# Order of work in the mixer of a mixer-plus-MoE layer, gathers two groups ahead, and LN2's bias on VectorE

## The chip, the cores and the metric
One Trainium2 chip, all eight cores, one launch. Each core computes 2048 of the 16384 tokens (a quarter of one of the two sequences) and talks to no other. The metric is the time of the slowest core in device microseconds.

## The reference
The layer maps x (2, 8192, 1024), float32, to the same shape; D is 1024.

```
x = LN(x)
h = x @ W_in + b_in                                  # D_IN = 2560
a = a_val * sigmoid(a_gate); a = causal depthwise conv, 31 taps, 512 channels
a = silu(LN(a));  s = b_gate * conv3(c_gate * v)
x = LN1(alpha * x + concat(a, s) @ W_out + b_out)
r = alpha * x + MoE(x)       # top 1 of 4 groups, then top 2 of its 4 experts, D_EXPERT = 256
x = LN2(r + sigmoid(r @ W_pg + b_pg) * (p @ W_pp))
```

## The kernel before
All orders are written out by hand, per engine, with semaphores; a program of one engine runs strictly in order. The work has three stages.

**Mixer (L299 to L1046).** 2048 tokens are four tiles `tt` of 512. A tile goes through eight slots `sl`. `proj(tt, sl)` (L350) is the input projection of slot `sl`: two blocks of 128 channels in slots 0 to 3 (value and gate of the 31-tap group), three in slots 4 to 7. ScalarE's `side` (L510) evacuates one of them; VectorE makes the gated product in `glu` (L622, slots 0 to 3) or the whole short convolution in `short` (L656 to L670, slots 4 to 7). SyncE moves each gated block within SBUF to the layout G (L1014), from which `conv` (L373) computes the 31 taps on TensorE. Its result Y gets its statistics (`ystat`, L677), is normalised (`ynorm`, L531), transposed (`ctr`, L383) and passed through SiLU (`swish`, L539). `outp` (L394) is the output projection of 128 tokens j; `resid` (L687 to L696) adds the residual and takes statistics, GpSimd makes the reciprocal root (L893, L895), `norm` (L701, L703) ends LN1. Then ScalarE casts x1 to bf16 (`hicast`, L546), VectorE takes the rest (`low`, L710), TensorE transposes both (`split`, L402, L407), ScalarE copies them (L555), and `logits` (L416, L420) are the router's. `choose_a`, `rank`, `choose_b`, `rank_over` and `choose_c` (L716 to L802) find experts, weights and slot numbers; GpSimd scatters the bf16 rows (L922) and two weights per token (L925, L929) to DRAM.

The loop runs over `tt` from 0 to 5. In step tt, tile tt is projected and convolved (convolution in slots 4 to 7); tile tt-1 is normalised, output-projected (slots 2 to 4), and goes through the logits (slots 4 to 7); tile tt-2 goes through choose_a, b, c in slots 0, 1, 2 and is scattered in slots 3 and 4. `plan` gives the PSUM banks 0 to 5 to the jobs in turn, so a job waits until the job six places ahead of it in the list was read.

SyncE's queue loads x (`xs_load`, L973), the residual R (L1005), tables, fills the slot array in DRAM with zeros (L1028, 6 MB), stores x1 (L1038). GpSimd's queue loads W_in and W_out and copies thirteen of the sixteen experts' weights from fp32 to bf16 within DRAM (`weights_in`, L1282, one per two slots); experts 0 to 2 are loaded as fp32 directly (L1267, L1274).

**Experts (L1049 to L1371).** Sixteen experts: rows are loaded (L1321), transposed (L1119), gate and up (L1143), down (L1164), results stored to y_spill.

**Last stage (L1505 to L1668).** Sixteen groups g of 128 tokens, in a software pipeline over t. GpSimd gathers y (L1634), VectorE adds alpha x1 (L1598), ScalarE casts and copies (L1557, L1563), TensorE computes r @ W_pg and p @ W_pp (L1533, L1540), ScalarE the tanh (L1572), VectorE the product and sum (L1609, L1615), ScalarE the squares and the normalisation (L1579, L1586), GpSimd the root (L1640 to L1646), VectorE multiplies by g (L1624), GpSimd adds b (L1651), SyncE stores (L1667). GpSimd in step t: gather t, root of group t-5, addition of b to group t-7. Each waits in order:

```
g = t
if g < 16:
    if g >= 8:
        q.wait_ge(s["act"], at("act", ("on", g - 8)))
    q.indirect_dma_start(out=yr[:, g % 8, :], ...)
...
g = t - 7
if 0 <= g < 16:
    q.wait_ge(s["dve"], at("dve", ("og", g)))
    q.tensor_tensor(ob[:, g % 3, :], ob[:, g % 3, :], bc_b2, ALU.add)
```

## Time and profile before

| | us |
|---|---|
| three runs, median (lowest, highest) | 984.22 (980.85, 985.22) |
| profiled execution, its own time | 985.06 |
| its span on the slowest core (core 1) | 983.4 |
| spans of all cores | 943.6 to 983.4, granted clock 0.821 to 0.833 |
| busy: TensorE, VectorE, ScalarE, GpSimd | 625.9, 462.1, 304.1, 205.2 |

Times of the profile are microseconds from the span's start on core 1, the slowest. A busy time is the sum of an engine's instructions. A wait is put down to the event that ended it. The granted clock is the share of TensorE's full clock (2.4 GHz) that the chip granted over a stretch; the lower level is 1.2 GHz. The mixer lasts from 0 to 552 us, the experts to 773, the last stage to 983. The start of one instruction to the start of the next, with no wait between them, is what a step costs its engine.

### The profile page before, as it was taken

What the parts mean: (1) busy time and instruction counts of PE and PEld (TensorE: products, weight loads), DVE (VectorE), ACT (ScalarE), POOL (GpSimd) and SP (SyncE); (2) the same over time, 40 slices, a digit from 0 to 9 for tenths busy, and PEclk for the clock granted to TensorE, in tenths of its full rate; (3) what the DMA queues carried; (4) which work ended last, traced back from release to release, by engine and by line L of the source; (5) the groups of instructions that cost most, each with busy time, mean ns of one, the idle gap of its engine ahead of it and who ended that gap; (6) DMA issues with size and microseconds to landing.
All of it is one profiled execution on the core that took longest, in us unless ns stands there. A gap on an engine that the chain in (4) does not pass through costs nothing.

```text
span 983.4 us, 13139 instructions; the slowest of 8 cores (943.6 to 983.4 us)
## 1 busy us (share of the span) xinstructions
PE 625.9 (64%) x3969; PEld 320.4 (33%) x3969; DVE 462.1 (47%) x936; ACT 304.1 (31%) x422; POOL 205.2 (21%) x285
## 2 busy tenths in 40 slices
PE   0545679994879769678230169975889396545670
PEld 0222344462335434343120135443344142112220
DVE  0556445974578346867625023321334243423463
ACT  1511135243413530342220123222121256334362
POOL 1323002201043003311331300000000203223257
PEclk9977779997998979798655579987989789677695
DMA  8793995996066966598483659499784843243222
GB/s 172 154 169 69 248 275 95 205 121 186 11 132 89 144 126 111 93 121 178 110 175 93 116 157 265 126 279 213 210 284 111 253 161 89 82 129 109 84 98 115
DMA packets 49744, 146.52 MB, mean 149 GB/s; under 512 B 14974, under 2 KB 17550, under 8 KB 48790
## 3 DMA queue, kind: packets, MB, share of 16 engines
q1 hardware_dynamic: 40774, 96.84, 34.0%
q0 software_dynamic: 8896, 48.78, 30.3%
q8 instruction: 36, 0.59, 0.3%
q14 instruction: 38, 0.31, 0.1%
HBM read 139.56 MB, written 60.53 MB: 203 GB/s over the span
## 4 chain that ended last, share of the span: by engine, by line
PE 34%; DMA 24%; DVE 16%; issue 10%; ACT 6%; POOL 5%; SPq 4%; DVEq 1%; POOLq 1%; ACTq 0%
PE pb L350 11%; DMA arena<-y_spill,dst_i 7%; PE pb L1143 6%; DMA arena<-xslot_spill 5%; PE pb L1164 5%; DMA xslot_spill<-arena,dst_i 4%; PE pb L373 3%; DMA arena<-arena 3%; POOL arena L1651 2%; PE pb L1533 2%; DMA pps<-pp 2%; DVE arena L687 2%; DMA arena<-cw_spill 2%; DVE arena L691 1%; DMA arena<-rows 1%
## 5 line engine op out<-in xcount | busy, mean ns | idle before, releaser
L350 PE MATMUL pb<-arena 128*128 128x512 bf16 x640 | 164.9, 419 | 43.7 <-DVE arena L622 20.7
L350 PEld LDWEIGHTS pb<-arena 128*128 128x128 bf16 x640 | 65.3, 105 | 131.9 <-issue 76.2
L1143 PE MATMUL pb<-arena 128*128 128x416 bf16 x512 | 94.8, 344 | 0.0
L1533 PE MATMUL pb<-arena 128*128 128x512 bf16 x256 | 73.9, 440 | 0.0
L1230 DVE TENSOR_TENSOR arena<-pb,arena 128x416 f32<-128x416 f32 x32 | 18.9, 590 | 107.9 <-DMA arena<-cw_spill 61.0
L1598 DVE SCALAR_TENSOR_TENSOR arena<-arena 128x1024 f32<-128x1024 f32 x16 | 19.6, 1225 | 99.6 <-DMA arena<-y_spill,dst_i 93.9
L1164 PE MATMUL pb<-arena 128*128 128x512 bf16 (+1 forms) x256 | 63.3, 402 | 2.1 <-DVE arena L1208 2.0
L1143 PEld LDWEIGHTS pb<-arena 128*128 128x128 bf16 x512 | 50.4, 99 | 42.5 <-issue 3.7
L394 PE MATMUL pb<-arena 128*128 128x512 bf16 x256 | 62.1, 386 | 1.7 <-DVE t L764 1.7
L1540 PE MATMUL pb<-arena 128*128 128x512 bf16 x64 | 23.9, 463 | 57.5 <-DVE arena L1609 57.5
L1651 POOL TENSOR_TENSOR arena<-arena 128x1024 f32<-128x1024 f32 x16 | 39.3, 2461 | 79.5 <-DVE arena L1624 79.2
L510 ACT ACTIVATE arena<-pb,pps 128x512 f32<-128x512 f32 x32 | 21.9, 685 | 105.9 <-PE pb L350 101.4
L373 PE MATMUL pb<-arena 128*128 128x128 bf16 x576 | 45.2, 225 | 4.3 <-DVE arena L670 3.2
L622 DVE SCALAR_TENSOR_TENSOR arena<-pb,pps,arena 128x512 bf16<-128x512 f32 x16 | 12.0, 749 | 68.8 <-ACT arena L510 53.5
L1119 PE MATMUL pb<-idb,arena 128*128 128x128 bf16 x192 | 18.7, 256 | 40.0 <-DMA arena<-xslot_spill 32.5
L546 ACT CAST arena<-arena 128x1024 bf16<-128x1024 f32 x16 | 16.9, 1053 | 88.4 <-DMA xslot_spill<-arena,dst_i 78.9
L1175 ACT COPY arena<-pb 128x1024 bf16<-128x1024 bf16 x24 | 24.3, 1012 | 56.8 <-PE pb L1119 56.8
L710 DVE TENSOR_TENSOR arena<-arena 128x1024 bf16<-128x1024 f32 x16 | 19.5, 1221 | 43.7 <-ACT arena L546 43.7
L1533 PEld LDWEIGHTS pb<-arena 128*128 128x128 bf16 x256 | 27.8, 111 | 37.5 <-issue 18.9
L555 ACT COPY arena<-pb 128x1024 bf16<-128x1024 bf16 x32 | 31.3, 1019 | 25.3 <-PE pb L402 17.6
L1634 POOL DMA_INDIRECT arena<-y_spill,dst_i x16 | 16.1, 1006 | 110.1 <-PE pb L1508 106.6
L402 PE MATMUL pb<-idb,arena 128*128 128x128 bf16 x128 | 12.2, 252 | 39.6 <-ACT arena L546 24.4
(237 smaller groups left out, 1088.6 us busy)
## 6 DMA issues: line engine op xcount, KB each, us to landing
we_spill<-w_e POOLq DMA_DIRECT2D x13, 1536.0 KB, 20.3
arena<-we_spill SPq DMA_DIRECT2D x39, 512.0 KB, 12.9
arena<-xs SPq DMA_DIRECT2D x32, 512.0 KB, 17.1
y_spill<-arena SPq DMA_DIRECT2D x24, 512.0 KB, 11.1
x_spill<-arena SPq DMA_DIRECT2D x16, 512.0 KB, 7.5
arena<-x_spill SPq DMA_DIRECT2D x16, 512.0 KB, 5.4
out<-arena SPq DMA_DIRECT2D x16, 512.0 KB, 2.8
xslot_spill<-arena SPq DMA_DIRECT2D x1, 6144.0 KB, 39.9
```

What stands on the lines that cost most here:

```text
L350: i_ = pe.matmul(b[:, :], slab[sl][:, dc, k * 128:(k + 1) * 128], xnT[:, dc, :], start=dc == 0, stop=dc == 7)
L373: pe.matmul(o, G[:, blk, j:j + 128], Tm[:, blk, j, :], start=j == 0, stop=False)
L394: pe.matmul(b[:, :], catT[:, c, j * 128:(j + 1) * 128], wo[:, c, hs], start=c == 0, stop=False)
L510: a.activation(sgv[:, n % 2, :], bank_of["p", tt, sl, 1][:], f, bias=ppc(col)).then_inc(s["act"], up("act", ("emptied", ("p", tt, sl, 1))))
L555: a.copy(dst, bank_of[k, tt, j][:].bitcast(BF16).rearrange("p (c t) -> p c t", c=8)).then_inc(s["act"], up("act", ("emptied", (k, tt, j))))
L687: done(v.scalar_tensor_tensor(r1, r1, mv_in[:, g, 0:1], bc_ag, ALU.subtract, ALU.mult))
L1143: i_ = pe.matmul(banks[k][:, 0:WN], wgu[:, n % 5, u, dc, fc * 128:(fc + 1) * 128], xT[:, gi % 2, dc, cols], start=dc == 0, stop=dc == 7)
L1164: i_ = pe.matmul(banks[half_of[x_, h]][0:m, :], hid[:, n2 % 6, fc, off:off + m], wdn[:, n2 % 8, fc, h * 512:(h + 1) * 512], start=k == 0, ...
L1175: a.copy(xT[:, gi % 2, :, o:o + 128], banks[7][:].bitcast(BF16).rearrange("p (c t) -> p c t", c=8)).then_inc(s["act"], up("act", ("xT", x_)))
L1533: pe.matmul(bg[:, :], rT[:, k, dc, :], wpg[:, dc, hs], start=dc == 0, stop=False)
L1540: i_ = pe.matmul(banks[6 + h][:, :], pT[:, k, kc, :], wpp[:, kc, hs], start=kc == 0, stop=kc == 1)
L1651: q.tensor_tensor(ob[:, g % 3, :], ob[:, g % 3, :], bc_b2, ALU.add).then_inc(s["pool"], up("pool", ("ob", g)))
```

## The change
**Mixer.** The loop runs over five steps, not six. The convolution of block i is in slot i+2 instead of i+4. `outp(tt-1, sl)` is in slots 0 to 3, `resid` too, `norm` in slots 1 to 4, `low` and `hicast` in slots 2 to 5, the transposes and logits in slots 3 to 5. choose_a of tile tt-1 is in slot 6 of the same step, choose_b in slot 7, choose_c in slot 0 of the next step. `ystat`, `ynorm` and `ctr` of tile tt are in its own slots 6 and 7, `swish` in slot 0 of the next. All eight transposes of the next tile's x stand together in slot 7. The four scatters of rows stand together in slot 0, ahead of the eight scatters of weights; `resid` gets its own statistics buffers. On SyncE the loads of the next tile's x and the tables of step 0 are issued behind the moves of G, R is loaded in slot 6 of its own tile, x1 stored in slots 1 to 4. At the start, identity and per-channel table come first, and the third slab of W_in behind the halo's root. Twelve experts are copied (4 to 15), from step 1 on; experts 0 to 3 are loaded as fp32.

**Last stage.** Ten buffers for y instead of eight (the cast rows rb move to free space behind them); three gathers at t = 0, then gather t+2 in step t, waiting from g = 10 on for `on` of g-10. b is added on VectorE behind the multiplication by g, and the store of out waits for VectorE.

The diff, cut to its core:

```diff
-COPIED = tuple(range(3, 16))
+COPIED = tuple(range(4, 16))
@@ pe_1
-            for tt in range(6):
-                cur, prv, old = tt < 4, 1 <= tt < 5, 2 <= tt
+            for tt in range(5):
+                cur, prv = tt < 4, tt >= 1
                 for sl in range(8):
-                    if prv and sl == 4:
-                        outp(tt - 1, 3)
                     if cur:
                         proj(tt, sl)
-                    ...
+                    if prv and sl < 4:
+                        outp(tt - 1, sl)
+                    if cur and 2 <= sl <= 5:
+                        conv(tt, sl - 2)
+                    if prv and sl == 3:
+                        split(tt - 1, 0)
+                    if prv and sl == 4:
+                        split(tt - 1, 1)
+                        logits(tt - 1, 0)
+                        split(tt - 1, 2)
+                        logits(tt - 1, 1)
+                    if prv and sl == 5:
+                        split(tt - 1, 3)
+                        logits(tt - 1, 2)
+                        logits(tt - 1, 3)
+                    if cur and sl == 7:
+                        if tt < 3:
+                            xtr(tt + 1, range(8))
+                        if prv:
+                            rank(tt - 1)
+                        ctr(tt)
+                    if sl == 0 and tt >= 2:
                         rank_over(tt - 2)
+            rank(3)
+            rank_over(3)
@@ act_1
+                    if prv and sl == 0:
+                        swish(tt - 1)
+                    if prv and 2 <= sl <= 5:
+                        hicast(tt - 1, sl - 2)
                     if cur:
                         side(tt, sl)
                     if cur and tt < 3 and 1 <= sl <= 4:
                         xcast(tt + 1, sl - 1)
...
+                    if prv and sl == 7:
+                        tanhs(tt - 1)
+                    if cur and sl == 7:
+                        ynorm(tt)
+                        if tt < 3:
+                            xev(tt + 1, range(8))
@@ dve_1
                     if cur and sl < 4:
                         glu(tt, sl)
...
+                    if prv and sl < 4:
+                        resid(tt - 1, sl)
+                    if cur and sl < 4 and tt < 3:
+                        xstat(tt + 1, sl)
...
+                    if prv and sl == 0 and tt >= 2:
                         choose_c(tt - 2)
+                    if prv and 1 <= sl <= 4:
+                        norm(tt - 1, sl - 1)
+                    if prv and 2 <= sl <= 5:
+                        low(tt - 1, sl - 2)
+                    if cur and sl == 6:
+                        ystat(tt)
...
                     if prv and sl == 6:
+                        choose_a(tt - 1)
                     if cur and sl >= 4:
                         short(tt, sl - 4)
+                    if prv and sl == 7:
+                        choose_b(tt - 1)
+            choose_c(3)
@@ pool_1
-                    if prv and 2 <= sl <= 4:
-                        for j in ((0,), (1,), (2, 3))[sl - 2]:
+                    if prv and sl < 4:
+                        g = (tt - 1) * 4 + sl
+                        q.wait_ge(s["dve"], at("dve", ("mv1", g)))
+                        power(("rs1", g), mv1[:, g, 1:2], rs1[:, g:g + 1])
...
+                    if tt >= 2 and sl == 0:
+                        for j in range(4):
+                            scatter(tt - 2, j)
+                        for j in range(4):
+                            scatter_w(tt - 2, j)
                     weights_in(q, tt, sl)
@@ sp_1
+                    if tt == 0 and sl < 4:
+                        if sl == 0:
+                            for j in range(4):
+                                sp.wait_ge(s["act"], at("act", ("xcb", 0, j)))
+                        xs_load(1, sl)
@@ dve_l
+                    v.wait_ge(s["dve"], at("dve", ("og", g)))
+                    v.tensor_tensor(ob[:, g % 3, :], ob[:, g % 3, :], bc_b2, ALU.add).then_inc(
+                        s["dve"], up("dve", ("ob", g)))
@@ pool_l
-                g = t
-                if g < 16:
-                    if g >= 8:
-                        q.wait_ge(s["act"], at("act", ("on", g - 8)))
+                for g in range(3) if t == 0 else (t + 2,):
+                    if g >= 16:
+                        continue
+                    if g >= 10:
+                        q.wait_ge(s["act"], at("act", ("on", g - 10)))
...
-                g = t - 7
-                if 0 <= g < 16:
-                    q.wait_ge(s["dve"], at("dve", ("og", g)))
-                    q.tensor_tensor(ob[:, g % 3, :], ob[:, g % 3, :], bc_b2, ALU.add).then_inc(
-                        s["pool"], up("pool", ("ob", g)))
```

## Rows read from the trace of the kernel before

**Rows 1.** Busy time in two stretches: PE, PEld, DVE, ACT, POOL, clock, DMA share, GB/s
```profile
254.00:359.00 105.00, 82.09 (x588) 43.56 (x586) 67.44 (x160) 35.71 (x45) 23.67 (x36) 0.89 0.65 104
773.00:983.00 210.00, 112.10 (x511) 45.09 (x510) 82.81 (x113) 91.22 (x129) 77.31 (x80) 0.75 0.38 120
```

**Rows 2.** Chain of waits, last stage, one turn: start, duration, what
```profile
853.88 1.24 DVE arena L1598
...
859.10 2.34 POOL arena L1651
861.59 7.38 DMA arena<-y_spill,dst_i
```

**Rows 3.** Chain of waits, last stage, first gate matmuls
```profile
789.15 3.41 PE pb L1533 x8
...
796.96 1.73 PE pb L1533 x8
...
802.68 1.73 PE pb L1533 x8
```

**Rows 4.** Timeline of VectorE in the mixer: start, duration, instruction, wait before it
```profile
164.30 1.26 DVE L687 SCALAR_TENSOR_TENSOR arena<-arena,mv_in 128x1024 f32<-128x1024 f32 x1
...
168.80 0.75 DVE L622 SCALAR_TENSOR_TENSOR arena<-pb,pps,arena 128x512 bf16<-128x512 f32 x1
...
170.97 1.26 DVE L687 SCALAR_TENSOR_TENSOR arena<-arena,mv_in 128x1024 f32<-128x1024 f32 x1
...
182.51 1.20 DVE L710 TENSOR_TENSOR arena<-arena 128x1024 bf16<-128x1024 f32 x1
183.62 1.28 DVE L701 SCALAR_TENSOR_TENSOR arena<-arena,mv 128x1024 f32<-128x1024 f32 x1
...
186.28 1.28 DVE L687 SCALAR_TENSOR_TENSOR arena<-arena,mv_in 128x1024 f32<-128x1024 f32 x1
...
429.91 0.75 DVE L656 SCALAR_TENSOR_TENSOR arena<-pb,pps,arena 128x512 f32<-128x512 f32 x1 [0.35 <-ACT arena L510]
...
435.11 2.47 DVE L677 BATCH_NORM_STATS2 sty<-arena 128x6 f32<-128x512 f32 x4 [0.77 <-ACT arena L525]
...
437.98 0.21 DVE L716 COPY lgx<-pb 128x80 f32<-128x80 f32 x1
...
447.33 0.26 DVE L755 TENSOR_TENSOR tb<-pb,cum 128x96 f32<-128x96 f32 x1 [0.17 <-PE pb L383]
...
450.84 0.17 DVE L764 TENSOR_SCALAR t<-t 128x16 f32<-128x16 f32 x1 [1.62 <-ACT t L562]
...
455.22 0.16 DVE L789 TENSOR_TENSOR t<-pb,cumv 128x4 f32<-128x4 f32 x1 [0.17 <-DVE comb L782]
...
458.05 1.28 DVE L687 SCALAR_TENSOR_TENSOR arena<-arena,mv_in 128x1024 f32<-128x1024 f32 x1 [0.18 <-DVE dst_i L802]
```

**Rows 5.** Chain of waits, the start of tile 3's residual
```profile
370.46 1.30 DVE arena L687
```

**Rows 6.** What L546 waited for; landing of L922; timeline of VectorE, last router choice
```profile
  DMA xslot_spill<-arena,dst_i: 78.9, 5
...
DMA to landing us min/median/max: 2.9/5.1/13.6
...
516.40 0.24 DVE L716 COPY lgx<-pb 128x80 f32<-128x80 f32 x1 [2.93 <-PE pb L420]
```

**Rows 7.** Timeline of tile 0: VectorE, then SyncE's queue
```profile
78.77 0.75 DVE L622 SCALAR_TENSOR_TENSOR arena<-pb,pps,arena 128x512 bf16<-128x512 f32 x1 [15.35 <-DMA arena<-arena]
...
95.58 26.83 SPq L1028 DMA_DIRECT2D xslot_spill<-arena  x1
```

**Rows 8.** DMA issues: KB each, median us to landing
```profile
arena<-w_e POOLq DMA_DIRECT2D x9, 512.0 KB, 22.2
```

**Rows 9.** Timeline of GpSimd in tile 0
```profile
57.02 4.93 POOL L900 TENSOR_TENSOR nb_in<-mv_in,rs_in 128x1 f32<-128x1 f32 x1
```

More of the change, by code:

```diff
@@ L1021, in sp_1 @@
                                 s["ld_con"], up("ld_con", 0, 16))
-                    if tt == 0 and sl == 5:
+                    if prv and 1 <= sl <= 4:
+                        j = sl - 1
+                        sp.wait_ge(s["dve"], at("dve", ("x1", tt - 1, j)))
+                        g = (tt - 1) * 4 + j
+                        sp.dma_start(out=x1_dram[g * 128:(g + 1) * 128, :], in_=R[:, j, :]).then_inc(
+                            s["st_x1%d" % j], up("st_x1%d" % j, tt - 1, 16))
+                    if tt == 0 and sl == 6:
                         sp.wait_ge(s["dve"], at("dve", "zero"))
```

235 lines of the change are left out of this document (83 added, 152 removed).

## The prediction

> **What bounds the kernel now.** I read the granted clocks first (0.82 on all cores, so no core is disturbed), then busy time by stretch. There are three stages: the mixer and router (0 to 552 us, four tiles), the experts (552 to 773), and the last stage, sixteen groups of 128 tokens (773 to 983). The reader is to see in [rows 1] that no engine fills its stretch: in tile 2 TensorE is busy 82.1 of 105 us and VectorE 67.4; in the last stage VectorE is busy 82.8, ScalarE 91.2 and TensorE 112.1 of 210. So both stages are set by waits, and by the chain of waits I look for which.
>
> In the last stage the chain is a loop [rows 2]: the gathered y lands, VectorE adds x1 (L1598, 1.24 us), multiplies an older group by the gain, GpSimd adds b to that (L1651, 2.34 us), and only then issues the next gather, which takes 7.4 us. One turn is 861.59 + 7.38 - 853.88 = 15.1 us. Eight gathers (groups 8 to 15) go round it. Where the data were there (groups 0 to 5, all gathered at the start), TensorE set the pace: two halves each 802.68 - 796.96 = 5.7 us [rows 3].
>
> In the mixer the starts of the first residual step (L687) of each tile lie, for tiles 1, 3 and the drain, at 164.3, 370.5 and 458.1 [rows 4, 5]: two periods of 103.1 us in the mean, and one of 87.6. The gaps in it are TensorE waiting for the router's choice, ScalarE waiting for scatters of the tile before (L546, five waits, 78.9 us, [rows 6]), and slots where TensorE alone is full.
>
> **The change, part by part.**
>
> *Last stage.* Gathers go three ahead at once and then two groups ahead; ten buffers instead of eight; b is added on VectorE. The loop through L1651 and the gather is cut: gather t+2 now waits for the square sum of group t-6 only, four turns deep. What is late next: VectorE's turn, which today is 82.8/16 = 5.2 us of busy time, plus one more 128x1024 fp32 operation of 1.24 us (as L1598 in [rows 2]), so 6.4; ScalarE 91.2/16 = 5.7; TensorE 5.7 from [rows 3]. I take 6.8 us a group, the VectorE turn and 0.4 for semaphore gaps. The load of x1 has three buffers and is issued behind the store of out; its landing must stay within one such turn, or the period becomes the mean of the two. The first gate matmul starts at 789.15 [rows 3], the last group's is done at 789.15 + 16 x 6.8 = 898. Behind it: tanh, product, sum, squares, three small GpSimd operations, normalise, gain, b, store, about 12 us from durations of 0.6 to 1.3 us each and a store of 2.8. End at 910 instead of 983.4: 73 us less. Bounds: 5.7 a group gives 91 less; 8.6 (the second rival) 44 less.
>
> *Mixer, first tile.* The loads of x for the next tile and the tables are moved behind the small moves of G in SP's queue. Today the third gated product waits 15.4 us for a 34 KB move issued behind them [rows 7]. And the convolution of blocks 0 and 1 (four blocks of 0.77 us each) now fills slots 2 and 3, where TensorE idles. VectorE would be through tile 0 some 25 us earlier. But the zero fill still stands in SP's queue: its issue lasts from 95.6 to 122.4, and the residual's loads (L1005) are issued behind it, today after four more x loads of 2.5 us, then at once, at about 122. The fill itself lands some 15 us after its issue ends, the loads behind it a little later, so the first L687 can start at about 140, not 164.3: 24 us. Bounds: 20 (landing 4 us later) to 38 (if the fill starts 14 us earlier).
>
> *Mixer, tile period.* All of VectorE's work of a tile, in its own order, from the distances in [rows 4]: residual 168.80 - 164.30 = 4.5, gated product and the next tile's statistics 170.97 - 168.80 = 2.2, low part 183.62 - 182.51 = 1.1, norm 186.28 - 183.62 = 2.7: 10.5 x 4 = 42. Short convolution 4.4 (429.91 to 434.34) x 4 = 17.6. Statistics of Y 2.9, choose_a 447.33 - 437.98 = 9.4, choose_b 7.9 less its wait for the tanh of 1.6 and 0.5 around it, both hidden in the new place, = 5.8, choose_c 2.8: 20.9. Sum 80.5 us; TensorE's same tile is 82 at today's granted 0.89 [rows 1]. New bubbles by the new order: ScalarE now casts x1 (1.05 us) ahead of the activation (0.7) that the gated product needs, 2.0 us in slot 2 and 0.8 in slots 3 and 4 each; slot 5, where projection 5 waits for banks that the short convolution of slot 4 frees, 4.7; the tile's end, where the eight transposes wait for both last short convolutions, because choose_a stands ahead of them, 4.5. That is 12.8, so 93 us for tile 2; tile 1 has no choose_c (90), tile 3 no next tile's statistics and transposes (84). So L687 starts at 140, 230, 323 and 407 instead of 458: 51 us. Bounds: 80.5 a tile (VectorE's and about TensorE's sum) gives 77 less, today's 103 gives 24 less.
>
> The twelve scatters of a tile now stand together on GpSimd in slot 0, 1.24 us each, 15 us; behind them queue the reciprocal root of block 1, which its norm needs about 2 us later than it comes, and the expert copies. That costs nothing in the tiles; without that cover it is 2 to 5 us a tile. In SP's queue the store of x1 now goes behind the moves of G of the next slot, whose convolution is two slots away: hidden.
>
> *Drain.* Today from 458.05 to the last router choice at 516.40 [rows 4, 6] 58.4 us, with waits for scatters in it. After: residual and choose_c 7.3, residual and norm 7.2, twice all three 16.6, norm and low 3.8, low 1.1, transposes to logits 4.2, and 3.6 for block 1's root behind the scatters: 44, so 14 less. From there on (choice 18 us, twelve scatters 15 us) the same work in the same order.
>
> I take 7 us back from the mixer for denser DMA: twelve expert copies instead of thirteen, but in 267 us of tiles instead of 330. It is an estimate.
>
> *Experts.* Expert 3 is no longer copied ahead but loaded as fp32 by GpSimd at the stage's start, 3 x 512 KB with a landing of 22 us [rows 8], ahead of p. It is wanted some 24 us behind the first expert, so it doesn't stop TensorE itself, but it shares the engines with the first rows: +4. Bounds: -5 to +22.
>
> *Sum*, against this execution's own 985.1 us (span 983.4 and 1.7 around it; the median of the three runs is 984.2, within 0.1%): 985.1 - 51 - 14 + 7 + 4 - 73 = 858.
>
> **One more thing weighed.** In [rows 9] a GpSimd operation on 128x1 elements took 4.93 us where VectorE ran a multiplication as long (L636, 4.96 us each); like ones on GpSimd take 0.2 us elsewhere. With b moved to VectorE, VectorE is busy 6.4 of 6.8 us, so GpSimd finds fewer gaps; that is the second rival. The Trainium skill says (SBUF - State Buffer, Who interferes with whom) that the two engines share one pair of ports as an exclusive lock and that whoever comes second waits out the whole instruction; the trace agrees with it in 4.93 us. By that rule the move both frees GpSimd of its 2.34 us and puts each of its four remaining steps behind a VectorE operation.
>
> **Rivals.**
> 1. *The mixer gives nothing but the drain and the first tile.* DMA or the in-order ScalarE takes the place of the waits removed and the period stays at 103. For it: DMA's share is 0.65 already in tile 2 [rows 1]. Against: VectorE's and TensorE's sums of 80 to 82 leave 20 us free. Time: 858 + 27 = 885, and with the first tile's 24 lost too 909.
> 2. *GpSimd is locked out in the last stage.* Its turn of three small operations and a gather issue, each behind one VectorE operation: 4 x 1.24 + 2.6 + 1.1 = 8.6 us. For it: [rows 9]. Against: gathers run ahead and need it only once in four turns. Time: 858 + 16 x 1.8 = 887.
> 3. *TensorE stays at 1.2 GHz in the last stage.* Its mean grant there is 0.75 [rows 1]. At the low level eight matmuls take 3.41 instead of 1.73 [rows 3]; a group some 10.5. Time: 858 + 16 x 3.7 = 917. Against: it was at the full level within 5 us of the first matmuls and held it while groups came without a pause.
> 4. *Slower than before.* The cast of x1 stands ahead of the activation on ScalarE and waits for the scatter of the tile before; the activation then holds the gated product, VectorE and TensorE. The twelve casts of the last three tiles decide. The scatter landed in 13.6 us at worst [rows 6]: 12 x 13.6 = 163 more, 1021. It is slower than before from a mean wait of 127/12 = 10.6 us on. For it: five such waits of 16 us today. Against: the scatters now leave some 10 us ahead of the first cast, and go out four in a row, so one late landing serves all four.
>
> That the gathers don't run ahead at all would be the last stage as it is: 931; nothing in the code's waits speaks for it.
>
> **Chances.** Forecast (828 to 880) 0.62; rival 1 0.13; rival 2 0.08; rival 3 0.04; rival 4 0.03; below 828, both stages near their floors, 0.08; no gathers ahead 0.02. Range 826 to 905. What a measurement can tell from no change is 0.5% (5 us): faster 0.95, same 0.02, slower 0.03.
>
> **What would show it.** L1598 6 to 7.5 us apart instead of 15, its wait for y_spill almost gone, the last stage 135 to 140 us long. First L687 near 140, and 90 to 93 apart. The wait for xslot_spill ahead of L546 short. Experts 217 to 225. Wrong it would be made by L1598 waiting for x_spill, by VectorE waiting on the activation L510 in slots 2 to 5 for more than 2 us, or by projections waiting behind choose_a for more than 10 us.

## The result, and where the time went

The changed kernel takes 923.0 us (median of four runs, 914.0 to 952.2) where the kernel before took 984.7 beside it. The ratio is 0.934, with a 95% interval of 0.927 to 0.941. Forecast were 858 us and a range of 826 to 905, so the kernel is faster, as said, but 65 us slower than said, and the time is outside the range. Line numbers of the changed kernel differ a little: the first residual step is L691 (L687 before), the adding of x1 L1594 (L1598), the copy of an expert's weights L1278.

In some runs, that of 952.2 us among them, the cores of one die show a lower clock; these are left out of every ratio and of every time of an experiment, and where that leaves one or two runs, their own times are given.

The stages below are cut at the same instructions on all eight cores, in one profiled run of each kernel, and the median over the cores is given. The mixer of the kernel before, profiled four times (here and in the first three kernels of the next section), had periods of 297.9 to 302.6 us together and a drain of 52.7 to 56.3, so differences of some 5 us between two profiles say little. "Start" is the first residual step (L691), a "period" runs from one tile's first residual step to the next one's, "choice" is the first instruction of a tile's router choice (L720), "gate" the experts' gate matmuls (L1139):

| us, median of 8 cores | before | after | change | forecast |
|---|---|---|---|---|
| start | 162.1 | 140.9 | -21 | -24 |
| three tile periods, together | 297.9 | 320.2 | +22 | -27, and 7 taken back |
| drain, to the last choice | 52.7 | 52.6 | 0 | -14 |
| last choice to first gate matmul | 57.8 | 67.3 | +9 | 0 |
| first to last gate matmul | 176.9 | 172.7 | -4 | +4 |
| last stage, from its first L1594 (L1598) | 195.8 | 124.0 | -72 | -73 |

The windows answer [rows 1]: tile 2 and the last stage of the changed kernel on its slowest core, core 4, from which the rows of this section are (PE, PEld, DVE, ACT, POOL busy, clock, DMA share, GB/s).

```profile
244.00:357.00 113.00, 87.97 (x589) 48.07 (x588) 69.94 (x167) 37.55 (x48) 28.46 (x44) 0.82 0.60 108
782.00:912.00 130.00, 94.76 (x512) 41.56 (x510) 99.35 (x129) 90.36 (x129) 50.04 (x64) 0.88 0.55 193
```

In the last stage VectorE is now busy 99 of 130 us and the clock's mean grant went from 0.75 to 0.88. The tile did not get denser: 113 us instead of 105, with about as much work in it. The chain of waits of the last stage, in answer to [rows 2] (start, duration, what):

```profile
850.50 1.22 DVE arena L1594
851.72 1.20 DVE arena L1605 x2
...
854.34 1.24 DVE arena L1620
855.67 0.41 DVE arena L1623
...
856.81 1.22 DVE arena L1594
...
863.12 1.22 DVE arena L1594
```

The turn is 856.81 - 850.50 = 6.3 us, all of it VectorE's own operations; before it was 15.1 and held a gather's flight. The chain of the mixer, in tile 2, is another matter:

```profile
270.07 0.57 POOL we_spill L1278
...
279.72 0.54 SPq L993
280.31 0.71 SPq L993
281.06 0.71 SPq L993
281.81 35.55 DMA arena<-arena
317.36 0.24 issue
317.60 1.12 PE pb L373 x9
```

SyncE's last small move of G of the tile (L993, 32 KB each) is out at 281.8, and it lands 35.6 us later; L373 is the convolution that stands two slots behind it. On the other seven cores the same piece of the chain takes 32.1 to 40.9 us. The waits of the three tiles (what waited for what: us in total, times, longest; the first line is VectorE's statistics of Y, which wait for that convolution's result):

```profile
DVE sty L681 <- ACT arena L525: 40.9, 3, 18.7
...
PEld pb L373 <- issue: 36.6, 9, 16.9
PE pb L373 <- DMA arena<-arena: 33.9, 3, 16.4
```

GpSimd's timeline of the same tile shows what leaves just then. Twelve scatters stand in a row, and the copy of slot 0 can only go out behind them, with that of slot 2 eight microseconds after it and that of slot 4 another eleven later:

```profile
253.83 1.11 POOL L912 DMA_INDIRECT xslot_spill<-arena,dst_i  x1 [1.78 <-DVE dst_i L806]
...
269.11 0.96 POOL L925 DMA_INDIRECT cw_spill<-cwv,dst_i  x1 [0.30 <-issue]
270.07 0.57 POOL L1278 DMA_DIRECT2D we_spill<-w_e  x1
...
277.85 0.61 POOL L1278 DMA_DIRECT2D we_spill<-w_e  x1 [0.23 <-issue]
...
289.29 0.58 POOL L1278 DMA_DIRECT2D we_spill<-w_e  x1
```

And the windows through this stretch (columns as above): the DMA engines are at a quarter of their time while the scatters are issued, and full from 270 on, when the moves are on their way.

```profile
244.00:260.00 16.00, 16.00 (x79) 6.67 (x78) 13.96 (x34) 1.93 (x2) 6.81 (x11) 1.00 0.26 81
260.00:270.00 10.00, 8.03 (x62) 4.25 (x60) 7.14 (x10) 1.64 (x2) 7.87 (x8) 1.00 0.24 70
270.00:290.00 20.00, 18.92 (x151) 10.55 (x151) 15.45 (x20) 8.50 (x11) 11.55 (x22) 0.91 1.09 115
290.00:310.00 20.00, 11.38 (x81) 6.13 (x78) 11.96 (x22) 7.06 (x8) 0.00 (x0) 0.73 0.89 122
310.00:320.00 10.00, 2.40 (x20) 1.92 (x20) 0.00 (x0) 0.00 (x0) 0.00 (x0) 0.50 0.84 232
```

The wait is paid for a second time by the clock. TensorE runs out of work, the granted clock falls from 1.00 to 0.50 (1.2 GHz), and the first matmuls behind the wait are slow, 1.12 us for nine of them against 0.68 before it:

```profile
277.11 0.68 PE L373 MATMUL pb<-arena 128*128 128x128 bf16 x9
...
317.60 1.12 PE L373 MATMUL pb<-arena 128*128 128x128 bf16 x9 [12.21 <-DMA arena<-arena]
```

This gave Theory 1: the copies of the experts' weights (1.5 MB each in the profile's count) hold up the small moves of G, and the new order is the one that has to wait for them, as its convolution is two slots behind instead of four. Rivals: A, the moves wait in SyncE's own queue behind the 512 KB stores of x1; B, bubbles of the written order set the period.

### The profile page after: what moved, and what is told of

It reads as the page before. It is cut to its first block, busy times and chain, and to the rows that moved or that the text cites. A ratio compares the mean times of both kernels' runs of the same rounds, so it can differ in the third digit from the quotient of the medians.

```text
span 912.5 us, 13135 instructions; the slowest of 8 cores (889.4 to 912.5 us)
## 1 busy us (share of the span) xinstructions
PE 622.8 (68%) x3969; PEld 327.9 (36%) x3969; DVE 479.0 (52%) x952; ACT 302.9 (33%) x422; POOL 188.7 (21%) x271
## 4 chain that ended last, share of the span: by engine, by line
PE 30%; DMA 29%; DVE 17%; issue 9%; POOL 5%; ACT 4%; SPq 4%; DVEq 1%; ACTq 0%; POOLq 0%
DMA arena<-arena 11%; PE pb L1139 6%; DMA arena<-xs 6%; PE pb L1160 5%; PE pb L350 5%; DMA arena<-xslot_spill 5%; DMA arena<-cw_spill 4%; PE pb L1529 3%; PE pb L394 2%; SPq L993 2%; PE pb L373 2%; POOL cw_spill L925 2%; POOL cw_spill L921 2%; DVE arena L1620 1%; PE pb L1115 1%
## 5 line engine op out<-in xcount | busy, mean ns | idle before, releaser
L350 PE MATMUL pb<-arena 128*128 128x512 bf16 x640 | 164.6, 417 | 18.4 <-DVE arena L674 3.8
L350 PEld LDWEIGHTS pb<-arena 128*128 128x128 bf16 x640 | 65.2, 105 | 105.8 <-issue 49.9
L1139 PE MATMUL pb<-arena 128*128 128x416 bf16 x512 | 96.2, 348 | 0.0
L373 PE MATMUL pb<-arena 128*128 128x128 bf16 x576 | 50.5, 242 | 54.8 <-DMA arena<-arena 33.9
L1160 PE MATMUL pb<-arena 128*128 128x512 bf16 (+1 forms) x256 | 65.7, 413 | 6.8 <-DVE arena L1204 6.8
L1139 PEld LDWEIGHTS pb<-arena 128*128 128x128 bf16 x512 | 50.8, 100 | 44.0 <-issue 5.8
L394 PE MATMUL pb<-arena 128*128 128x512 bf16 x256 | 62.2, 386 | 4.5 <-issue 2.4
L1529 PE MATMUL pb<-arena 128*128 128x512 bf16 x256 | 61.8, 385 | 0.0
L373 PEld LDWEIGHTS pb<-arena 128*128 128x128 bf16 x576 | 38.5, 109 | 62.2 <-issue 57.7
L510 ACT ACTIVATE arena<-pb,pps 128x512 f32<-128x512 f32 x32 | 22.0, 687 | 82.9 <-PE pb L350 56.7
L492 ACT ACTIVATE arena<-arena,nb_in,rs_in 128x1024 bf16<-128x1024 f32 x16 | 19.8, 1240 | 75.9 <-POOL nb_in L895 65.1
L546 ACT CAST arena<-arena 128x1024 bf16<-128x1024 f32 x16 | 16.8, 1050 | 80.1 <-DVE arena L707 80.1
L1634 POOL DMA_INDIRECT arena<-y_spill,dst_i x16 | 19.5, 1218 | 110.8 <-DMA y_spill<-arena 105.5
L1115 PE MATMUL pb<-idb,arena 128*128 128x128 bf16 x192 | 17.8, 248 | 34.5 <-DMA arena<-xslot_spill 25.7
L1160 PEld LDWEIGHTS pb<-arena 128*128 128x128 bf16 (+1 forms) x256 | 25.8, 104 | 41.1 <-issue 18.5
L1189 ACT ACTIVATE arena<-pb 128x416 f32<-128x416 f32 x32 | 16.6, 518 | 64.4 <-PE pb L1139 46.1
L394 PEld LDWEIGHTS pb<-arena 128*128 128x128 bf16 x256 | 23.6, 99 | 36.4 <-issue 12.1
L886 POOL TENSOR_TENSOR rs<-mv,eps 128x1 f32<-128x1 f32 x16 | 4.8, 299 | 151.0 <-DVE mv L700 91.5
L1529 PEld LDWEIGHTS pb<-arena 128*128 128x128 bf16 x256 | 24.8, 99 | 27.7 <-issue 1.7
```

What stands on the lines that cost most here:

```text
L350: i_ = pe.matmul(b[:, :], slab[sl][:, dc, k * 128:(k + 1) * 128], xnT[:, dc, :], start=dc == 0, stop=dc == 7)
L373: pe.matmul(o, G[:, blk, j:j + 128], Tm[:, blk, j, :], start=j == 0, stop=False)
L394: pe.matmul(b[:, :], catT[:, c, j * 128:(j + 1) * 128], wo[:, c, hs], start=c == 0, stop=False)
L492: a.activation(xcb[:, j, :], XS[:, j, :], AF.Identity, bias=nb_in[:, g:g + 1], scale=rs_in[:, g:g + 1]).then_inc(s["act"], up("act", ("xcb ...
L510: a.activation(sgv[:, n % 2, :], bank_of["p", tt, sl, 1][:], f, bias=ppc(col)).then_inc(s["act"], up("act", ("emptied", ("p", tt, sl, 1))))
L1115: i_ = pe.transpose(b[:, dc * 128:(dc + 1) * 128], xr[:, i % 4, dc * 128:(dc + 1) * 128], idb[:])
```

## The experiments

### Which part of the change brought the gain

Four kernels on one chip, where the kernel before took 992.2 us. First the whole change of the last stage in the kernel before, and nothing else:

```diff
-        yr = wguf[:, 0:8192].rearrange("p (k d) -> p k d", k=8)
+        yr = wguf.rearrange("p (k d) -> p k d", k=10)
...
-                g = t
...
+                for g in range(3) if t == 0 else (t + 2,):
...
+                    v.tensor_tensor(ob[:, g % 3, :], ob[:, g % 3, :], bc_b2, ALU.add).then_inc(
+                        s["dve"], up("dve", ("ob", g)))
...
-                    q.tensor_tensor(ob[:, g % 3, :], ob[:, g % 3, :], bc_b2, ALU.add).then_inc(
-                        s["pool"], up("pool", ("ob", g)))
```

> The kernel before with the whole change of the last stage (ten buffers, gathers ahead, b on VectorE) and nothing of the mixer's. Theory (all of the gain lies in the last stage, the mixer's new order gives about nothing): last stage 130 us instead of 210, total 985 - 80 = 905, that is 18 us below the changed kernel. Rival (the two parts share the gain as predicted, mixer and drain giving 30 us or more): total 930 or more.

Measured: 917.2 us, ratio 0.926 (0.923 to 0.929); last stage 124.2 us in the median of the cores, 72 less than before. That is 75 us less than on the same chip before, where 80 were expected. The changed kernel's 0.934 (0.927 to 0.941) is not below this one's, so the change of the mixer adds nothing that these runs can tell.

The gathers ahead alone, b left on GpSimd (the first two parts of this diff, without the last two):

> The kernel before with ten buffers and gathers ahead, but b still added on GpSimd. Theory (the loop of one turn is cut by the gathers alone, as a gather now has two more turns): first residual steps 6 to 7 us apart, total 903 to 912. Rival (GpSimd is locked out by VectorE while it adds b, 2.34 us or more each): 9 us a group or more, total 945 or more.

Measured: 930.6 us, ratio 0.939 (0.936 to 0.942), last stage 137.7 us. Between the two expectations: the loop is cut, but b on GpSimd costs 13 to 14 us of the last stage. A stretch of its chain of waits (core 1):

```profile
875.25 3.38 POOL arena L1652
878.70 4.43 DMA out<-arena
```

The addition took up to 3.38 us (median 2.35), and the chain goes on from it through the store of out to the three output buffers. I had not put a price on that loop; that it is the whole of the 13 to 14 us is inferred.

b on VectorE alone, gathers where they were (the last two parts alone):

> The kernel before with b added on VectorE, gathers not ahead, eight buffers. Theory (the next gather then waits for the square sum of ScalarE's turn, which needs the group two back, so a loop of two turns is left: (7.4 + 1.24 + 5.7 + 1.0) / 2 = 7.7 us a group for groups 8 to 15): 985 - 8 x 7.4 = 926, range 910 to 935. Rival (the gather's flight stays in a loop of one turn, only 2.34 us shorter): 985 - 8 x 2.3 = 967.

Measured: 933.4 and 938.7 us in two runs, ratio 0.944 (0.939 to 0.949), last stage 144.6 us, 51 us less than before. VectorE's timeline (core 4) shows the loop of two turns that was expected, a pair 6.3 us apart and then a wait for the gather: 870.68 - 854.67 = 16.0 us for two groups, 8.0 each against the 7.7 worked out.

```profile
854.67 1.22 DVE L1598 SCALAR_TENSOR_TENSOR arena<-arena 128x1024 f32<-128x1024 f32 x1
870.68 1.23 DVE L1598 SCALAR_TENSOR_TENSOR arena<-arena 128x1024 f32<-128x1024 f32 x1 [9.61 <-DMA arena<-y_spill,dst_i]
877.00 1.22 DVE L1598 SCALAR_TENSOR_TENSOR arena<-arena 128x1024 f32<-128x1024 f32 x1
```

So either cut opens the loop of one turn and brings some 50 to 60 us; both together 72.

The changed kernel with the last stage as before (the same diff taken back in it):

> The changed kernel with the last stage as before: new order of mixer and router, three experts' copies fewer in time, nothing of the last stage's. Theory (mixer about nothing: first residual step 22 us earlier, drain's end about even, experts 9 us longer): total 985 to 1003. Rival (the mixer gives what was predicted less the range's slack, 30 us or more): total 955 or less.

Measured: 996.6 us in one run, beside 992.2 before, within the theory's 985 to 1003: the new mixer alone brings nothing; whether it costs a few us, one run can't tell. Start 142.9 instead of 162.1, periods together 323.0, last choice to gate 70.4: what the first tile gives is lost behind it.

### What holds the tiles

Four edits of the changed kernel, each by itself: no copies, stores of x1 moved, convolution a slot later, short convolution ahead of the choice. Against the kernel before, their totals have wide intervals (some 3% either way), so the tiles' periods are what is read. First no copies:

```diff
-COPIED = tuple(range(4, 16))
+COPIED = ()
```

> The changed kernel with no copies of the experts' weights at all (COPIED is empty; GpSimd loads every expert as fp32 in the expert stage, so only the mixer is to be read, the total rises for the experts' sake). Theory 1 (the copies, now bunched behind the twelve scatters, fill the DMA engines while the small moves of G are on their way, and the convolution two slots behind waits for them): moves of G land in 2 to 5 us, TensorE's wait for them at the convolution falls from 33.9 us to under 5, and the three periods between the tiles' first residual steps, 101.4 + 113.2 + 107.4 = 322 us in the changed kernel, come to 285 to 295. Rival A (the moves wait in SP's own queue behind the 512 KB stores of x1): nothing changes, 315 or more. Rival B (bubbles of the written order set the period): 315 or more.

Measured: three periods 276.7 us in the median of the cores, 273 to 290 by core, less than expected. TensorE's wait for the moves of G is gone on all eight cores. Rivals A and B both said 315 or more, so neither explains the 43 us. VectorE's timeline (core 1), where the prediction had 140, 230, 323 and 407:

```profile
140.77 1.28 DVE L691 SCALAR_TENSOR_TENSOR arena<-arena,mv_in 128x1024 f32<-128x1024 f32 x1 [0.76 <-DMA arena<-xs]
...
232.06 1.28 DVE L691 SCALAR_TENSOR_TENSOR arena<-arena,mv_in 128x1024 f32<-128x1024 f32 x1
...
327.50 1.27 DVE L691 SCALAR_TENSOR_TENSOR arena<-arena,mv_in 128x1024 f32<-128x1024 f32 x1
...
413.69 1.28 DVE L691 SCALAR_TENSOR_TENSOR arena<-arena,mv_in 128x1024 f32<-128x1024 f32 x1 [0.18 <-DVE comb L786]
```

The DMA share of its tile 2 is 0.21, against 0.60. In all it takes 912.9 and 920.0 us in two runs, about as long as the changed kernel: the experts take 24 us longer (196.7) with the DMA engines at 0.92, the tiles 43 us less.

The stores of x1, all in slot 5:

```diff
-                    if prv and 1 <= sl <= 4:
-                        j = sl - 1
...
+                    if prv and sl == 5:
+                        for j in range(4):
...
+                            sp.dma_start(out=x1_dram[g * 128:(g + 1) * 128, :], in_=R[:, j, :]).then_inc(
```

> The changed kernel with the four stores of x1 of a tile all issued in slot 5, behind the last moves of G. Theory 1 (copies): the moves land as late as before, three periods 322 us within 6. Rival A (SP's queue, stores of x1 ahead of the moves): the moves of slots 2 and 3 land 10 us or more earlier, TensorE's wait at the convolution under 10 us in all, three periods 295 or less.

Measured: three periods 317.4 us against 320.2, and TensorE's wait for the moves stayed (39.3 us on core 1, against 30.3). The order in SyncE's queue is not it; rival A falls.

The convolution a slot later:

```diff
-                    if cur and 2 <= sl <= 5:
-                        conv(tt, sl - 2)
+                    if cur and 3 <= sl <= 6:
+                        conv(tt, sl - 3)
...
-                        yev(tt, sl - 2)
+                        yev(tt, sl - 3)
```

> The changed kernel with the convolution three slots behind instead of two (TensorE's and ScalarE's part in slots 3 to 6). Theory 1: one slot of some 12 us more for each move to land: TensorE's wait at the convolution falls from 33.9 to under 10 us, three periods 322 to about 300, if the statistics of Y, now right behind the last block, don't take it back (then 310). Rival B (bubbles of the order): no gain or a loss, 322 or more.

Measured: 333.1 us, so worse by 13: the number that rival B had, and mine missed. The wait for the moves did shrink, on core 1 in tile 3 from 18.0 to 9.1 us, but others took its place (waits of that tile):

```profile
DVE sty L681 <- ACT arena L525: 25.5, 1, 25.5
...
PE pb L350 <- DVE arena L660: 9.6, 1, 9.6
PE pb L373 <- DMA arena<-arena: 9.1, 1, 9.1
```

The statistics of Y stand in VectorE's slot 6, and the short convolutions, for whose banks projection 7 waits, stand behind them. So this order has a bubble of its own. In the mean over the cores its periods are 10.5, 1.6 and 2.8 us longer than the changed kernel's: nearly all of the loss is in the first one, where little was to be waited for, and in the others the shorter wait for the moves pays for most of it. Bubbles of the order exist, then, but they are not the 43 us that go with the copies.

The short convolution ahead of the choice:

```diff
-                    if prv and sl == 6:
-                        choose_a(tt - 1)
                     if cur and sl >= 4:
                         short(tt, sl - 4)
+                    if prv and sl == 6:
+                        choose_a(tt - 1)
```

> The changed kernel with the short convolution of slot 6 ahead of the first part of the router's choice on VectorE. Theory 1: three periods 322 within 6. Rival B (projection 7 and the transposes wait for banks behind the 9.4 us of the choice): 4 to 8 us less per tile, three periods 298 to 310, and the waits of TensorE for the short convolution gone.

Measured: 339.2 us, 19 worse, 7 to 9 in each period: neither expectation. The wait for the moves of G stayed (20.4 us on core 1 in tile 3) and the rank of the choice now came late as well (a wait of 5.8 us of L428 for L748). How the rest of the 19 us comes about I leave open; it gives rival B no support, but as the edit brought waits of its own, it is no clean test of the bubble that it was to take away.

### Is it the copies, or their place

The old order without copies, with the new last stage, completes a table of four:

```diff
-COPIED = tuple(range(3, 16))
+COPIED = ()
```

> The kernel before with the changed last stage and without any copy of the experts' weights: the old order of the mixer, four slots between gated product and convolution. Together with the old order with copies, the new order with copies (three periods between the tiles' first residual steps 312 to 330 us by core) and the new order without (273 to 280), it makes the fourth of four. Theory 1 (the copies' traffic hurts the new order because its convolution comes two slots behind the moves of G; the old order had four): the three periods, 302 to 315 with copies, come down by less than 12 us, to 292 or more. Rival (copies hurt any order alike, and the new order is worth the same 15 us or more with and without them): down by 30 us or more, to 275 or less.

| three periods, us | with copies | without | copies cost |
|---|---|---|---|
| old order | 302.6 | 283.1 | 19.5 |
| new order | 320.2 | 276.7 | 43.5 |

Neither expectation was met: the copies cost the old order 19.5, not under 12, and not as much as the new one. What Theory 1 says holds in kind (the new order suffers 24 us more in the periods), and the table says two things more. Without copies the new order is worth only 6.4 us of tile periods, hardly more than two profiles of one mixer differ by. And the copies hurt the old order in its drain as well: 56.2 us with them, 44.4 without, while the new order's drain is 52.6 either way. With the drain counted, the copies cost the old order 31 us and the new one 43.5. Total 922.7, ratio 0.935 (0.929 to 0.940).

Then four and eight copies in the changed kernel, placed by hand:

```diff
-            k = (tt * 8 + sl - 8) // 2
-            if tt >= 1 and sl % 2 == 0 and k < len(COPIED):
-                n = COPIED[k]
+            if (tt, sl) in COPY_AT:
+                n = COPIED[COPY_AT.index((tt, sl))]
```

```diff
+COPIED = (4, 7, 10, 13)
+COPY_AT = ((0, 6), (1, 6), (2, 6), (3, 6))
```

> The changed kernel with four copies instead of twelve (experts 4, 7, 10, 13), one each in slot 6 of tiles 0 to 3, where no move of G is on its way. Theory 1: three periods as without copies, 275 to 290 us; experts 180 to 190 us from first to last gate matmul (174 with twelve copies, 197 with none, DMA engines then full at 0.99); total some 900, below both kernels. Rival (any copy in the tiles costs as much as it saves later, the total is set by bytes alone): total 915 to 922, as with twelve and with none.

```diff
+COPIED = (4, 5, 7, 8, 10, 11, 13, 14)
+COPY_AT = ((0, 5), (0, 6), (1, 5), (1, 6), (2, 5), (2, 6), (3, 5), (3, 6))
```

> Eight copies (experts 4, 5, 7, 8, 10, 11, 13, 14), in slots 5 and 6 of tiles 0 to 3. Theory 1: the second copy's 20 us run into the next tile's moves of G: three periods 285 to 305, experts 175 to 182, total 900 to 910. Rival (bytes alone): 915 to 922.

Measured: three periods 280.0 and 277.1, so even eight copies cost the tiles nothing there. But the totals are 904.6 and 913.8 us in two runs with four, and 919.9 us with eight (ratio 0.931, 0.925 to 0.937): the copies in tile 0 delay the start from 141 to 152 and 169 us. Waits in the first tile of the kernel with eight (core 4):

```profile
DVE arena L692 <- DMA arena<-xs: 30.0, 1, 30.0
```

In tile 0 the zero fill (6 MB) and the loads of R are on their way, and the copies join them. Experts 197.8 and 186.1 us, longer than expected.

In the kernel with four copies, the eight scatters of the weights moved to slot 4 of GpSimd's program:

```diff
                         for j in range(4):
                             scatter(tt - 2, j)
+                    if tt >= 2 and sl == 4:
                         for j in range(4):
                             scatter_w(tt - 2, j)
```

> Four copies as before, and the eight scatters of the weights of a tile moved from slot 0 to slot 4 on GpSimd, so that the reciprocal roots of slots 1 to 3 don't queue behind twelve scatters. Theory (in the drain VectorE waited 7.4 us for such a root, in the tiles 0 to 2): the drain from its first residual step to the last choice 46 us instead of 52.7, total 5 to 9 us below the kernel with four copies alone. Rival (the scatters were off the path, or the later ones hold the experts' start): within 3 us of it.

Measured: 900.8 us, ratio 0.911 (0.907 to 0.915), against 904.6 and 913.8 without the move, so 4 to 13 us less where 5 to 9 were expected. The drain to the last choice is 45.9 us instead of 52.6; the three periods are 275.9, so in the tiles the scatters alone, without copies behind them, had cost little. The row of the changed kernel (core 4) that this answers, VectorE waiting in the drain for a reciprocal root behind the scatters:

```profile
492.39 1.28 DVE L707 SCALAR_TENSOR_TENSOR arena<-arena,rs 128x1024 f32<-128x1024 f32 x1 [7.39 <-POOL rs L888]
```

Now the same single move (this diff alone) in the changed kernel with all its twelve copies at their slots:

> The changed kernel with one move: the eight scatters of the weights go from slot 0 to slot 4 on GpSimd; all twelve copies at their slots (0, 2, 4, 6 of tiles 1 to 3). Theory 1a (the copies hurt because they leave in a bunch behind twelve scatters): periods two and three, 113.6 + 107.1 = 221 us in the changed kernel (medians of the cores), fall to 200 or less; drain to the experts' first matmul 120 to 114. Theory 1b (any copy in slots 0 to 3 meets the moves of G there): they stay at 212 or more, and only the drain is shorter.

Measured: second period 96.0 instead of 113.6, third 102.1 instead of 107.1 (92.5 to 123.0 by core), together 198: Theory 1a, the bunching. The second period is now as long as with no copies at all (96.0); of the third, 14.5 us of the copies' cost are left, and on core 6 TensorE still waits 32.9 us for moves of G in it. The kernel takes 897.2 us in one run. GpSimd's timeline (core 0): the copy of slot 0 leaves after four scatters, 14 us into the tile instead of 26.

```profile
240.73 1.11 POOL L912 DMA_INDIRECT xslot_spill<-arena,dst_i  x1 [1.77 <-DVE dst_i L806]
...
244.69 0.96 POOL L912 DMA_INDIRECT xslot_spill<-arena,dst_i  x1 [0.30 <-issue]
245.64 0.58 POOL L1279 DMA_DIRECT2D we_spill<-w_e  x1
```

Then the twelve copies elsewhere (this and the kernels below keep the split scatters):

```diff
+COPIED = (4, 5, 6, 7, 8, 9, 10, 11, 12, 13, 14, 15)
+COPY_AT = ((1, 4), (1, 5), (1, 6), (1, 7), (2, 4), (2, 5), (2, 6), (2, 7), (3, 4), (3, 5), (3, 6), (3, 7))
```

> The same twelve copies in slots 4 to 7 of tiles 1 to 3, and the split scatters. Theory 1 (the copies' place decides, not their bytes): three periods 277 to 290 us instead of 320, experts 172 to 180 us, total some 880 to 890, 0.895 to 0.905 of the time before. Rival (bytes: 1.5 MB read per copy and as much written cost the same wherever they go): three periods 305 or more, total 905 or more.

Measured: three periods 314.6 us, 920.1 in all, ratio 0.943 (0.936 to 0.949): the rival's numbers. A miss, and an instructive one: slots 4 and 5 are not places in time. GpSimd has nothing to wait for in them, so both copies leave as a pair as soon as the roots of slot 3 are done, and those of slots 6 and 7 as a pair behind the statistics of Y. Timeline of GpSimd in tile 1 (core 0), and a wait that follows:

```profile
182.71 1.12 POOL L1279 DMA_DIRECT2D we_spill<-w_e  x2
...
214.17 1.08 POOL L1279 DMA_DIRECT2D we_spill<-w_e  x2 [0.21 <-issue]
```

```profile
DVE arena L692 <- DMA arena<-xs: 14.3, 1, 14.3
```

The loads of x and R of that tile took 66.3 us to land (14.2 in the next kernel, core 0). The rival would have it that the bytes cost this time wherever they go; the kernel with eleven copies below, one fewer, decides against it.

Nine and six copies:

```diff
+COPIED = (4, 5, 7, 8, 10, 11, 13, 14, 15)
+COPY_AT = ((1, 5), (1, 6), (1, 7), (2, 5), (2, 6), (2, 7), (3, 5), (3, 6), (3, 7))
```

> Nine copies, in slots 5 to 7 of tiles 1 to 3, with the split scatters. Theory 1: three periods 275 to 282, first residual step at 141 (no copy in tile 0), experts 180 to 188, total 880 to 888. Rival (bytes): three periods 297 or more, total 900 or more.

```diff
+COPIED = (4, 6, 8, 10, 12, 14)
+COPY_AT = ((1, 5), (1, 6), (2, 5), (2, 6), (3, 5), (3, 6))
```

> Six copies, in slots 5 and 6 of tiles 1 to 3, with the split scatters. Theory 1: three periods 276, first residual step at 141, experts 186 to 192, total 883 to 890, 11 to 18 us below the kernel with four copies of which one stands in tile 0 (901, first residual step 151). Rival (bytes): three periods 288 or more.

Measured: three periods 279.1 and 280.3 us. Nine copies: 872 and 882 us in two runs; experts 178.5, a little better than expected. Six copies: 909 and 912; the tiles are as good, but the experts take 201.7 us, 10 more than expected. In the tiles it is the place that matters. In the experts the number does, but not evenly: none, four and six copies give 197 to 202 us, eight 186, nine 178.5, twelve 169 to 175. Why the first six bring nothing is open.

Last, the first tile (the kernel with nine copies, its zero fill behind the loop over the loads of R), and a filled-up version:

```diff
-                    if tt == 0 and sl == 6:
-                        sp.wait_ge(s["dve"], at("dve", "zero"))
...
+                    if tt == 0 and sl == 7:
+                        sp.wait_ge(s["dve"], at("dve", "zero"))
...
```

> The kernel with nine copies in slots 5 to 7, with the zero fill of xs_dram issued by SP behind the loads of R (slot 7 of tile 0) instead of ahead of them. The prediction's step (the loads of R, held behind the fill, set the first residual step): first residual step 8 us or more earlier, 133 or less. Rival (the trace of the changed kernel shows no wait for R there; it is TensorE's transposes and projection behind the short convolutions): first residual step at 139 to 142 as before, and the fill's bytes now meet the moves of G of tile 1: first period 92 to 105, total 0 to 12 us above the kernel with nine copies (887, undisturbed runs 872 and 882).

Measured: start 138.7 against 141.5 us, total 876.6, ratio 0.890 (0.886 to 0.894). R's loads have now landed before 123 us (133.7 at the earliest in the changed kernel), and the start gains 3. So the zero fill alone did not set the first tile's end. The timeline of VectorE around it (core 3):

```profile
140.82 0.75 DVE L627 SCALAR_TENSOR_TENSOR arena<-pb,pps,arena 128x512 bf16<-128x512 f32 x1 [10.41 <-ACT arena L511]
141.49 1.27 DVE L692 SCALAR_TENSOR_TENSOR arena<-arena,mv_in 128x1024 f32<-128x1024 f32 x1
```

VectorE waits for a projection of TensorE (through ScalarE's L511), and has no wait for R. The fill was close behind, though: with it in front, R's first load landed at 133.7 to 143.0 us in the changed kernel, and on two of its eight cores the first residual step waited 1.4 and 1.8 us for it.

```diff
+COPIED = (4, 5, 7, 8, 9, 10, 11, 12, 13, 14, 15)
+COPY_AT = ((1, 0), (1, 5), (1, 6), (1, 7), (2, 2), (2, 4), (2, 6), (3, 0), (3, 5), (3, 6), (3, 7))
```

> Eleven copies (all of experts 4 to 15 but 6), split scatters: slots 0, 5, 6, 7 of tile 1, slots 2, 4, 6 of tile 2, slots 0, 5, 6, 7 of tile 3. Theory 1 (places free of moves of G and of the loads of R cost nothing): three periods 278 to 286, experts 170 to 176 instead of 178, total 868 to 880, at or a little below the kernel with nine. Rival (near this number bytes decide after all): three periods 292 or more, total 885 or more.

Measured: **874.4 us, ratio 0.885 (0.882 to 0.889)**, three periods 280.0, experts 175.2, all three as expected: far below both kernels, and level with the kernel of nine copies (0.890, 0.886 to 0.894). It is the changed kernel with the scatters split and eleven copies placed where few other transfers run. Eleven copies there cost the tiles 3 us over none; the changed kernel's twelve cost 43.5.

## Why the prediction missed, by its own steps

*Last stage, 73 less: right, 72 measured.* The turn of 6.8 came out at 6.3, VectorE's own operations; 6.5 us in all of waiting for x1's load and 5.6 for y came on top and used up that gain. The forecast named the loop through L1651 and the gather; the two kernels with one cut each show that either opens it.

*First tile, 24 less at 140: the number right (141, 21 less), the reason right in part only.* The forecast had it set by the zero fill and the loads of R behind it. Those loads did land about when it said, but with the fill moved behind them the start stayed within 3 us. What sets it on most cores is TensorE: transposes and projection behind the last short convolutions. That both end at the same time is luck.

*Tile periods of 90, 93 and 84: wrong.* Measured 92.3, 113.6 and 107.1, each the median over the cores; they add up to less than the 320.2, as on three cores the first period is 101 to 103. The sum of VectorE's work and bubbles nearly holds: without copies 91.9, 96.0 and 87.6, some 8 us more than forecast in all. What failed are two sentences beside it. "That costs nothing in the tiles" was said of the copies that queue behind twelve scatters; I priced GpSimd's time, 15 us, and not what the delay does, which is to let three copies out within 20 us of each other, just when moves of G are in flight. And "whose convolution is two slots away: hidden" gave a move's landing no time at all; it takes 1.9 us where no copy is under way, and here it took 35.6. I did take 7 us for denser DMA, "an estimate", where the two-by-two table gives 43.5. [Rows 1] had the share of 0.65 in tile 2; a mean over the tile said nothing of when.

*Drain, 14 less: wrong.* On the slowest core it went from 58.3 to 52.7 us, on the median of the cores nowhere: part of the 14 was that core's own, as the median before was 52.7. The price for the root queued behind the scatters was 3.6 in my sum and 7.4 in the trace; with the scatters split the drain is 45.9, near the 44 worked out. And 9 us more are lost from the last choice to the first gate matmul (57.8 to 67.3), in every kernel that doesn't copy expert 3, 65 to 77 us. The last piece of the chain ahead of the first gate matmul is the load of the first rows, 7.7 to 14.3 us on the cores of the kernel before and 14.5 to 21.1 in the changed one. That the fp32 weights, four experts of them instead of three, share the engines with it is inferred. I had foreseen that sharing and put it at 4 for the stage as a whole; the stage behind it is 4 shorter, and both together are 5 longer. That copying expert 3 again would bring it back was not tried.

*Rivals.* It was the first that came, in its half about DMA ("takes the place of the waits removed"), at chance 0.13, and 14 to 38 us above its own prices (909 and 885): it let the periods stay as they were, where they grew by 22, and it counted the drain's 14 us as gained. The second, GpSimd locked out, did not decide: the turn is VectorE's. The wait that it named is in the trace, though. The small operation L1640 of the changed kernel (core 4):

```profile
L1640 POOL TENSOR_SCALAR arena<-arena x16: 190/877/1072, 814.7 to 901.0; 128x1 f32<-128x1 f32 x16
```

Its median of 877 ns is 4.6 times its shortest of 190. The ten long ones (0.80 us or more) start while VectorE is in L1594, L1611 or L1623, which read two inputs from SBUF, and end within 0.1 us of that instruction's end; the six short ones lie beside L1605, one input of which is in PSUM, or beside nothing. By the Trainium skill (SBUF — State Buffer, Who interferes with whom) a VectorE instruction with two SBUF inputs contends with a GpSimd instruction that reads SBUF; the trace agrees with it.

Rival 4 (ScalarE's cast waiting for the scatter) did not come, as L546 has no wait for a scatter in the changed kernel, nor did the low TensorE clock in the last stage: its mean was 0.88. Of the signs of being wrong, the wait of VectorE for L510 above 2 us did come (3.6 us at 278.8), but the kernel without copies has such waits too (up to 4.2 us on core 0), and its periods are short.

The miss of 65 us is, in medians over the cores, 42 in the periods, 14 in the drain and 9 ahead of the experts, with 3 more in the start, 1 in the last stage and 8 back in the experts: 61. The other 4 lie between medians over the cores and the slowest core, and are not divided further. The range ended at 905, though the first rival's own second price was 909, and nothing above a rival's price was allowed for.

## What to carry to other kernels

When a transfer's consumer is moved nearer to it, look up what else can be in flight at that very moment, not the mean DMA share of the stage; and when instructions are grouped on a queue that also issues background transfers, follow those transfers to the time at which they now leave. A "slot" of a written order is a place in time only on an engine that has something to wait for in it. Move background copies to stretches where no short transfer is awaited, and check the ends separately: with six copies or fewer the experts took some 20 us longer, and misplaced ones cost the tiles.

## What the runs showed of the hardware

A 32 KB move inside SBUF landed in 1.9 us (median of eight, nine-copies kernel, tile 1, core 0) and in 35.6 us where three copies of 1.5 MB were issued between 12 us before it and 8 us behind it, though moves are issued by SyncE and copies by GpSimd. By the Trainium skill (DMA: Bandwidth & Descriptors, Issuing engines are not separate DMA queues) transfers run on the same 16 engines and interleave whoever issued them; the trace agrees. The copies themselves landed in 17.7 us (median of tile 1 of the changed kernel, core 4) and, bunched, in 23.8 and 27.3 (tiles 2 and 3). While the DMA share was 1.09 in the window from 270 to 290 us, the engines moved only 115 GB/s, and 232 at a share of 0.84 from 310 to 320: in these windows a full share is not a full bandwidth.

A GpSimd operation on 128x1 elements that took 0.19 us otherwise took 0.80 to 1.07 us when it met a VectorE operation with two inputs in SBUF, and ended with it.
